# Gated-recurrence decoder: one score product for two segments, the second mirrored, and the first layer's levels one unit later

### What is the reference?

```python
def step(S, xs):
    qc, lfc, kc, vc = xs
    b = jnp.cumsum(lfc, axis=2)
    diff = b[:, :, :, None, :] - b[:, :, None, :, :]
    decay = jnp.exp(jnp.where(causal, diff, -jnp.inf))
    scores = jnp.einsum('bhtk,bhtsk,bhsk->bhts', qc, decay, kc)
    o = (jnp.einsum('bhts,bhsv->bhtv', scores, vc)
         + jnp.einsum('bhtk,bhkv->bhtv', qc * jnp.exp(b), S))
    bC = b[:, :, -1:, :]
    S_new = (jnp.exp(bC[:, :, 0, :])[..., None] * S
             + jnp.einsum('bhsk,bhsv->bhkv', kc * jnp.exp(bC - b), vc))
    return S_new, o
```

### What does the change do?

All levels of a layer but the last now take one product of each head for both segments. The second segment is written in reversed order of tokens, so the sided tile has keys in part 0 and queries in part 1, and a segment 1 score stands below the diagonal where segment 0's stands above. VectorE writes four parts a level in place of two. One masked copy a level goes into a shared tile `both` for five levels, two more part it; the two largest levels are put by ScalarE as before. The score product without decay stays one for each segment, the second with a mirrored copy of the keys that GpSimd makes. The values and the decayed keys of segment 1 are mirrored too. In layer 0 every level from 0 on comes one unit later on TensorE; in layer 1 it stays.

```diff
+MARKED = 5
+SCORES = 2 + len(LEVELS) + 1
+SIDES = 4 * len(LEVELS) + 2
+TAKES = MARKED + 4
...
+        mirrored_keys = at("mirrored_keys", [128, HEADS, SEG], 88960)
-        sided = [at(f"sided{i}", [128, HEADS, SEQ], 105344 + 4096 * i) for i in range(2)]
+        sided = [at(f"sided{i}", [128, 2, HEADS, SEG], 105344 + 4096 * i) for i in range(2)]
+        both = at("both", [128, HEADS, SEG], 81024)
...
+                gp.memset(both[:, :, :], 0.0).then_inc(scores_zeroed, 1)
...
                 gp.wait_ge(decay_done, L + 1)
+                gp.wait_ge(keys_done, 2 * L + 1)
+                gp.tensor_copy(mirrored_keys[:, :, ::-1], keys[:, :, SEG:SEQ]).then_inc(keys_done, 1)
                 for j, half in enumerate(LEVELS + (SEG,)):
...
-                gp.wait_ge(sided_done, 16 * (L + 1))
-                gp.tensor_tensor(kdec[:, :, 0:SEG], sided[1][:, :, 0:SEG], diff[0][:, :, 0:1].broadcast_to([128, HEADS, SEG]), ALU.mult).then_inc(kdec_done, 1)
-                gp.tensor_tensor(kdec[:, :, SEG:SEQ], keys[:, :, SEG:SEQ], diff[0][:, :, SEG:SEQ], ALU.mult).then_inc(kdec_done, 1)
+                gp.wait_ge(sided_done, SIDES * (L + 1))
+                gp.tensor_tensor(kdec[:, :, 0:SEG], sided[1][:, 0, :, :], diff[0][:, :, 0:1].broadcast_to([128, HEADS, SEG]), ALU.mult).then_inc(kdec_done, 1)
+                gp.tensor_tensor(kdec[:, :, SEQ - 1:SEG - 1:-1], keys[:, :, SEG:SEQ], diff[0][:, :, SEG:SEQ], ALU.mult).then_inc(kdec_done, 1)
...
-                    if (it, s) == (4, 0):
-                        put(12)
-                        put(13)
+                    if (it, s) in ((4, 1 - L), (4, 2 - L)):
+                        put(MARKED + s - 1 + L)
                     if (it, s) == (4, 1):
-                        put(14)
-                        put(15)
                         act.wait_ge(end_diff, L + 1)
...
+                    if (it, s) == (4, 3 - L):
+                        put(len(LEVELS))
...
-                def put(i):
-
-                    act.wait_ge(scored, 17 * L + i + 1)
-                    src = bank[4 + i % 4][:, :].rearrange("p (h t) -> p h t", h=HEADS)
-                    if i == 16:
+                def put(j):
+
+                    act.wait_ge(scored, SCORES * L + j + 3)
+                    src = bank[score_bank(j + 2)][:, :].rearrange("p (h t) -> p h t", h=HEADS)
+                    if j == len(LEVELS):
                         act.activation(scores_x[:, :, :], src, ACT.Copy).then_inc(scores_put, 1)
                         return
-                    act.wait_ge(scores_taken, 12 * (L + 1))
-                    half = LEVELS[i // 2 - 1]
+                    act.wait_ge(scores_taken, TAKES * (L + 1))
+                    half = LEVELS[j]
                     for s0 in range(0, SEG, 2 * half):
-                        t = slice(s0 + half, s0 + 2 * half)
-                        done = act.activation(scores[s0:s0 + half, i % 2, :, t], src[s0:s0 + half, :, t], ACT.Copy)
+                        low, high = slice(s0, s0 + half), slice(s0 + half, s0 + 2 * half)
+                        act.activation(scores[low, 0, :, high], src[low, :, high], ACT.Copy)
+                        done = act.activation(scores[high, 1, :, low], src[high, :, low], ACT.Copy)
                     done.then_inc(scores_put, 1)
...
-                    if 0 <= m < 6:
-                        take(2 * m)
-                        take(2 * m + 1)
+                    j = m - 2 + L
+                    if j == -1:
+                        take(0)
+                        take(1)
+                    if 0 <= j < MARKED:
+                        take(j + 2)
+                    if j == MARKED:
+                        part_scores()
...
+                        pieces = ((slice(0, T), slice(0, T)),)
+                        if GROUPS[it] == 2:
+                            pieces = ((slice(0, SEG), slice(0, SEG)), (slice(SEQ - 1, SEG - 1, -1), slice(SEG, SEQ)), (slice(SEQ, T), slice(SEQ, T)))
+                        for dst, src in pieces:
+                            done = dve.tensor_tensor(out[:, dst], bank[in_bank(L, it, r)][:, src], rstd[:, src], ALU.mult)
+                        done.then_inc(bank_read, 1)
...
                 def side(j):
 
                     half = (LEVELS + (SEG,))[j]
-                    e, z, q, k = (t.rearrange("p h (n t) -> p h n t", t=2 * half)
-                                  for t in (diff[j % 2][:, :, :], sided[j % 2][:, :, :], proj[:, 0, :, 0:SEQ], keys[:, :, 0:SEQ]))
+                    last = j == len(LEVELS)
+                    e, q, k = (t.rearrange("p h (n t) -> p h n t", t=2 * half) for t in (diff[j % 2][:, :, :], proj[:, 0, :, 0:SEQ], keys[:, :, 0:SEQ]))
                     if j >= 2:
-                        dve.wait_ge(scored, 17 * L + 2 * j)
+                        dve.wait_ge(scored, SCORES * L + j + 1)
                     if j == 0:
-                        dve.wait_ge(keys_done, L + 1)
+                        dve.wait_ge(keys_done, 2 * L + 1)
                         dve.wait_ge(q_gated, L + 1)
                     if j == 1:
                         dve.wait_ge(decay_done, L + 1)
-                    dve.wait_ge(diff_exp, 16 * L + 2 * j + 1)
-                    dve.tensor_tensor(z[:, :, :, 0:half], e[:, :, :, 0:half], k[:, :, :, 0:half], ALU.mult).then_inc(sided_done, 1)
-                    dve.wait_ge(diff_exp, 16 * L + 2 * j + 2)
-                    dve.tensor_tensor(z[:, :, :, half:], e[:, :, :, half:], q[:, :, :, half:], ALU.mult).then_inc(sided_done, 1)
+                    for which, factor in enumerate((k, q)):
+                        dve.wait_ge(diff_exp, 16 * L + 2 * j + 1 + which)
+                        part = slice(0, half) if which == 0 else slice(half, 2 * half)
+                        if last:
+                            dve.tensor_tensor(sided[j % 2][:, which, :, :].unsqueeze(2), e[:, :, :, part], factor[:, :, :, part], ALU.mult).then_inc(sided_done, 1)
+                            continue
+                        for seg in range(2):
+                            n = SEG // (2 * half)
+                            z = (sided[j % 2][:, which, :, :] if seg == 0 else sided[j % 2][:, which, :, ::-1]).rearrange("p h (n t) -> p h n t", t=2 * half)
+                            dve.tensor_tensor(z[:, :, :, part], e[:, :, n * seg:n * (seg + 1), part], factor[:, :, n * seg:n * (seg + 1), part], ALU.mult).then_inc(sided_done, 1)
+
+                def mask(n):
+                    return consts[:, C_MASK + 128 * n:C_MASK + 128 * (n + 1)].bitcast(i32).unsqueeze(1).broadcast_to([128, HEADS, SEG])
 
                 def take(i):
 
-                    dve.wait_ge(scored, 17 * L + i + 1)
-                    src = bank[4 + i % 4][:, :].rearrange("p (h t) -> p h t", h=HEADS)
-                    if i >= 2:
-                        dve.wait_ge(scores_taken, 12 * L + i - 1)
-                    else:
+                    dve.wait_ge(scored, SCORES * L + i + 1)
+                    src = bank[score_bank(i)][:, :].rearrange("p (h t) -> p h t", h=HEADS)
+                    if i == 0:
                         dve.wait_ge(tables_in, 16)
-                        dve.wait_ge(scores_zeroed, L + 1)
-                    mask = consts[:, C_MASK + 128 * (i // 2):C_MASK + 128 * (i // 2 + 1)].bitcast(i32)
-                    dve.copy_predicated(scores[:, i % 2, :, :], mask.unsqueeze(1).broadcast_to([128, HEADS, SEG]), src).then_inc(scores_taken, 1)
+                        dve.wait_ge(scores_zeroed, 2 * (L + 1))
+                    if i >= 3:
+                        dve.wait_ge(scores_taken, TAKES * L + i)
+                    dst = scores[:, i, :, :] if i < 2 else both[:, :, :]
+                    dve.copy_predicated(dst, mask(max(i - 1, 0)), src).then_inc(scores_taken, 1)
+
+                def part_scores():
+
+                    dve.wait_ge(scores_taken, TAKES * L + MARKED + 2)
+                    for seg in range(2):
+                        dve.copy_predicated(scores[:, seg, :, :], mask(1 + MARKED + seg), both[:, :, :]).then_inc(scores_taken, 1)
 
...
                 def score(i, left, right):
 
-                    if i == 16:
-                        pe.wait_ge(scores_put, 5 * L + 1)
-                    elif i >= 4:
-                        pe.wait_ge(scores_taken, 12 * L + i - 3)
+                    if i >= 4:
+                        pe.wait_ge(scores_taken, TAKES * L + i - 3)
                     elif i == 3:
                         pe.wait_ge(past_copied, L + 1)
                     for h in range(HEADS):
-                        mm = pe.matmul(bank[4 + i % 4][:, 128 * h:128 * (h + 1)], left(h), right(h), start=True, stop=True)
+                        mm = pe.matmul(bank[score_bank(i)][:, 128 * h:128 * (h + 1)], left(h), right(h), start=True, stop=True)
                     mm.then_inc(scored, 1)
 
                 def score_level(j):
 
                     if j < 0:
                         pe.wait_ge(q_gated, L + 1)
```

(52 more changed lines are left out.)

### What does the profiler show before the change?

One profiled execution on the slowest core, in us unless ns is written; L12 is line 12 of the kernel. 1 busy time (PEld: TensorE's weight loads), 2 busy tenths in 40 slices (PEclk: granted clock), 3 DMA queues, 4 the chain that ended last, 5 costly groups with the idle time before them and its releaser, 6 DMA issues.

```text
span 875.6 us, 14673 instructions
## 1 busy us (share of the span) xinstructions
PE 853.2 (97%) x5647; PEld 750.2 (86%) x5647; DVE 679.1 (78%) x811; ACT 567.8 (65%) x691; POOL 175.2 (20%) x151
## 2 busy tenths in 40 slices
PE   6999999999999999999999999999999999999996
PEld 5999999999999999999888777777777777777776
DVE  5876686777765547977686889989898989898964
ACT  6745666545453437636867779687878778787842
POOL 4332065755520122322540000000000000000001
PEclk9999999999999999999999999999999999999998
DMA  8842237555587634423475799999999999999911
GB/s 301 299 139 97 74 124 280 192 188 189 172 327 265 216 127 169 144 97 122 172 251 201 271 394 392 372 360 389 356 393 340 413 323 422 322 416 312 409 64 51
DMA packets 52405, 222.03 MB, mean 254 GB/s; under 512 B 6208, under 2 KB 6336, under 8 KB 51694
## 3 DMA queue, kind: packets, MB, share of 16 engines
q1 hardware_dynamic: 50670, 209.61, 65.5%
q0 software_dynamic: 960, 9.50, 2.9%
q10 hardware_dynamic: 720, 2.18, 0.6%
HBM read 214.25 MB, written 7.47 MB: 253 GB/s over the span
## 4 chain that ended last, share of the span: by engine, by line
PE 91%; ACT 4%; DVE 3%; issue 1%; POOL 1%; DMA 1%; DVEq 0%; ACTq 0%; POOLq 0%
PE bank L1736 41%; PE bank L1432 12%; PE bank L1433 12%; PE bank L1434 12%; PE bank L1461 3%; PE bank L1792 2%; PE bank L1580 2%; PE bank L1517 2%; PE bank L1708 1%; ACT sb_w_hi L561 1%; PE bank L1745 1%; POOL at_square L418 1%; DVE sb_w_lo L1006 1%; DMA sb_raw<-in_in_units_dram 1%; DVE sb_w_lo L959 0%
## 5 line engine op out<-in xcount | busy, mean ns | idle before, releaser
L959 DVE TENSOR_TENSOR sb_w_lo<-sb_raw,sb_w_hi 128x1024 fp32r<-128x1024 f32 (+1 forms) x116 | 169.6, 1463 | 66.8 <-ACT sb_w_hi L561 65.7
L561 ACT ACTIVATE sb_w_hi<-sb_raw 128x1024 fp32r<-128x1024 f32 (+1 forms) x116 | 127.2, 1102 | 122.8 <-PE bank L1434 121.4
L1432 PE MATMUL bank<-at_act_hi,sb_w_hi 128*128 128x264 f32 x672 | 194.1, 289 | 8.1 <-DVE sb_w_lo L959 8.1
L1433 PE MATMUL bank<-at_act_lo,sb_w_hi 128*128 128x264 f32 x672 | 191.5, 285 | 0.0
L1434 PE MATMUL bank<-at_act_hi,sb_w_lo 128*128 128x264 f32 x672 | 191.2, 285 | 0.0
L1736 PE MATMUL bank<-sb_w_hi,at_packed 128*96 128x512 f32 (+1 forms) x768 | 189.5, 375 | 0.4 <-issue 0.2
L1006 DVE TENSOR_TENSOR sb_w_lo<-at_raw_e,sb_w_hi 128x1408 fp32r<-128x1408 f32 (+1 forms) x112 | 159.8, 1447 | 26.1 <-ACT sb_w_hi L629 26.1
L629 ACT ACTIVATE sb_w_hi<-at_raw_e 128x1408 fp32r<-128x1408 f32 (+1 forms) x112 | 139.2, 1244 | 37.5 <-PE bank L1736 37.5
L1006 DVE TENSOR_TENSOR sb_w_lo<-sb_raw,sb_w_hi 128x1408 fp32r<-128x1408 f32 (+1 forms) x104 | 149.8, 1479 | 16.5 <-ACT sb_w_hi L629 16.5
L1736 PEld LDWEIGHTS bank<-sb_w_hi,at_packed 128*96 128x96 f32 x768 | 122.3, 161 | 38.6 <-issue 0.6
L629 ACT ACTIVATE sb_w_hi<-sb_raw 128x1408 fp32r<-128x1408 f32 (+1 forms) x104 | 130.4, 1261 | 32.6 <-PE bank L1736 31.8
(11 more groups left out here) (261 smaller groups left out, 1301.7 us busy)
## 6 DMA issues: line engine op xcount, KB each, us to landing
sb_raw<-in_moe_w_up_dram SPq DMA_DIRECT2D x36, 704.0 KB, 7.2
at_raw_e<-in_moe_w_down_dram SPq DMA_DIRECT2D x49, 512.0 KB, 7.0
at_raw_e<-in_moe_w_gate_dram SPq DMA_DIRECT2D x35, 704.0 KB, 9.1
sb_raw<-in_up_units_dram SPq DMA_DIRECT2D x44, 512.0 KB, 3.3
sb_raw<-in_moe_w_gate_dram SPq DMA_DIRECT2D x29, 704.0 KB, 8.9
sb_raw<-in_in_units_dram SPq DMA_DIRECT2D x39, 512.0 KB, 3.7
sb_raw<-in_moe_w_down_dram SPq DMA_DIRECT2D x39, 512.0 KB, 5.0
at_raw_e<-in_moe_w_up_dram SPq DMA_DIRECT2D x28, 704.0 KB, 6.2
```

The costliest lines, as they stand in the source:

```text
L561: act.activation(w_hi[s][:, 0:kts, :], raw[s][:, 0:kts, :], ACT.Copy).then_inc(hi_done, 1)
L959: dve.tensor_tensor(w_lo[s][:, 0:kts, :], raw[s][:, 0:kts, :], w_hi[s][:, 0:kts, :].bitcast(f32), ALU.subtract).then_inc(lo_done, 1)
L1432: pe.matmul(out[:, 0:T], w_hi[s][:, k, :], hi[:, c, :], start=(c == 0), stop=False)
L1433: pe.matmul(out[:, 0:T], w_hi[s][:, k, :], lo[:, c, :], start=False, stop=False)
```

### How long did it take before?

| what | value |
|---|---|
| median of 3 runs | 876.43 us (876.25 to 877.71) |
| the profiled execution, its own time | 877.75 us |
| its span in the trace | 875.6 us |
| TensorE matmul busy | 853.2 us, 97% of the span |
| VectorE busy | 679.1 us, 78% |
| ScalarE busy | 567.8 us, 65% |
| GpSimd busy | 175.2 us, 20% |
| mean granted TensorE clock | 0.994 |
| chain that ended last | TensorE 91%, line 1461 (score products) 3% |

### What happened to the run time?

Change in run time: -1.1%.

The changed kernel takes 866.95 us (866.76 to 867.34, 4 runs) against 876.34 us (875.45 to 877.71) of the kernel before: ratio 0.9889, 95% interval 0.9875 to 0.9902, 9.4 us faster. The forecast was 861.5 us.

What follows compares the result with a forecast made beforehand. TensorE, running nearly without a pause in the score stage, was taken as the bound. Gains of 12.0, 3.9 and 0.9 us made 16.8 us; less 1.8 us of waits, net 15 us: 861.5 us, range 858.0 to 866.5.

Steps and rivals of the forecast that it cites:

- Seven levels in two layers lose half of their products, 13 of them worth 0.92 us each.: Score stage, both layers: one product of four heads replaces two, half of 16 records; 13 levels give back 12.0 us.
- The stop of 1.97 us before level 0 goes, with its slow clock: 3.9 us for the stop and the level, 0.9 us for the matmuls behind.: First layer: level 0 moves behind the next unit, saving 3.9 us, plus 0.9 us on about eight slow matmuls.
- VectorE's work per unit stays just under TensorE's 3.85 us.: Score stage: VectorE, with four short products but one masked copy a level, stays below TensorE's new 2.93 + 0.92 us.
- Perhaps 0.5 us where the late copy of scores holds back the sample sums.: ScalarE's late score copy delays the sample sums, perhaps 0.5 us, within 1.8 us of waits in all.
- No clock is lost in the likely case.: Score stage: the 15 us net counts 1.8 us of waits; lost clock is named only for the 891 us way.
- the sum: Whole kernel: 16.8 us of gains less 1.8 us of expected waits, net 15 us.
- Waits of 0.1 to 0.7 us at levels of the second layer.: Second layer: TensorE waits 0.1 to 0.7 us at levels without sample products beside them, from slower sides and shorter products.
- The mirrored reads and writes cost nothing.: Second segment's reversed order: the mirrored read and write were given no extra time in the forecast.
- The strongest way to the other side, eight stops with loss of clock and 891 us.: VectorE becomes slower; TensorE stops at about eight levels, 3.9 us each, 31 against 16.8 us; chance of slower 0.04.

### Why the direction was right and the size was not

The main cause of the measured gain is the matmuls left out: the joint product for both segments alone, with the first layer's levels at their old units, took the kernel from 876.38 to 865.21 us. The main cause of the shortfall against the forecast is a new stop of TensorE that the two parts make together: in the first layer TensorE waited 2.41 us for ScalarE's copy of the sample sums and then ran most of the next unit at half rate. VectorE, held back by GpSimd's subtractions, came late, and ScalarE waited for it with that copy behind. With only that copy moved ahead of the late scores the kernel took 863.16 us, and with only the first layer's subtractions of levels 2 to 6 replaced by a memset 863.7 us.

- *Seven levels in two layers lose half of their products, 13 of them worth 0.92 us each.* Right. A level of 8 records stands in the chain with 0.89 to 1.16 us where one of 16 took 1.78 to 1.96 us.
- *The stop of 1.97 us before level 0 goes, with its slow clock: 3.9 us for the stop and the level, 0.9 us for the matmuls behind.* The stop went, but the shift (the first layer's levels one unit later) was worth less. Alone, with two products as before, it gave 2.7 us, and put on top of the joint product it cost 1.7 us (866.95 against 865.21 us). Its worth was read off the kernel before; with the joint product the stop it removes is only 1.10 us at full clock. It was also read off one execution of 877.75 us, 1.3 us above the median that the forecast started from; ten further runs of that kernel had mean granted clocks of 0.994 to 0.997 against its 0.994.
- *VectorE's work per unit stays just under TensorE's 3.85 us.* This is the step that failed. It took VectorE's level as the trace before showed it and one masked copy off, and so put nothing for the time that the copy had covered. A weight split that starts beside one of GpSimd's subtractions ends 1.08 us after it: 2.26 us for 1.23. In the kernel before, two masked copies stood ahead of the split, and it took 1.56 us; the change removes one of them. A level without a free moment cost VectorE 4.49 us after the change, 4.27 us before it, and 3.44 us with the subtractions of levels 2 to 6 replaced by a memset. So VectorE grew slower while TensorE's unit with its level shrank to 3.81 us, and in the first layer VectorE had no free moment from 45.8 to 72 us.
  The Trainium skill, page "SBUF — State Buffer", section "Who interferes with whom", says that a VectorE instruction with two SBUF inputs contends with a GpSimd instruction that reads SBUF. The same page of the Trainium skill, section "SBUF: two separate sides", says that whichever of the two starts first has the shared ports for its whole instruction. The trace agrees: the split (two SBUF inputs) ended 1.08 us behind the subtraction's end, while the bank read, with one input from PSUM, kept its 0.41 us beside it.
- *Perhaps 0.5 us where the late copy of scores holds back the sample sums.* The place was right and the size was five times too small: 2.41 us. With GpSimd's subtractions of levels 2 to 6 replaced by a memset 0.9 us of it was left, so 1.5 us come from the blocking. With the copy moved ahead of the late scores the whole stop was gone, so none of it comes without ScalarE's order.
- *No clock is lost in the likely case.* Wrong: the unit behind the stop ran from 82.21 to 86.94 us, 4.73 us in place of the 2.93 us between two levels of the kernel before (359.65 - 354.94 - 1.78), so 1.8 us more. Stop and slow unit are 4.2 us. With the wait of 1.0 us named below, stops and lost clock come to 5.3 us where 1.8 us were in the sum: 3.5 of the 5.6 us between the 15 us forecast and the 9.4 us measured. The rest was not taken apart. Part of it is likely the execution that the shift was priced on: the two profiled spans, 875.6 and 865.0 us, differ by 10.6 us and the medians by 9.4 us.
- *Waits of 0.1 to 0.7 us at levels of the second layer.* They came to 0.14 us without a matmul from 349 to 396 us; a wait of 1.0 us at the transposes of the values, where VectorE's bank reads were late, was not in the sum. The same wait of 0.97 us stood there with the levels at their old units.
- *The mirrored reads and writes cost nothing.* Borne out: the score product without decay took 275 ns a record with reversed queries and 275 ns without, and VectorE's four 256-column products, two of them written in reverse, took 1.35 us a level, in place of the 1.4 to 1.5 us estimated.
- *The strongest way to the other side, eight stops with loss of clock and 891 us.* It did not come: TensorE never waited for a weight split in that stage, and no wait for a sided tile is among its waits of 0.2 us and more. In the first layer the lateness reached it once, through ScalarE's list.

With the sample sums copied first and the levels shifted, 13.2 us of the forecast 15 us are there. Left are waits of 1.30 and 0.96 us for VectorE at the transposes of the values. That both cures together, the copy first and the subtractions out of the way, would remove the first of them was not tried.

### What carries over to other kernels?

Before you compare an engine's new load with a new, shorter period, look which of its instructions run beside those of another engine that hold them back. An instruction that you remove may have covered such a time, and then what is saved comes back as blocking. Two improvements read off the same trace need not add; here one gave 11.2 us, the other 2.7 us and both 9.4 us. When a stage gets tighter, look in each in-order engine for a short copy that frees a bank and stands behind something that can be late; moving it ahead was worth 3.8 us here.

### What did the runs show of the hardware?

- A stop of TensorE can cost more than its length. After stops of 1.97 and 2.41 us the mean granted clock was 0.74 and 0.64 in the stretch (half rate, 1.2 GHz, in matmuls at 0.22 us start to start, where 0.12 us is full rate); after stops of 0.88, 1.10 and 1.30 us it stayed at 1.00. TensorE had been busy without a pause before each. These are single executions, and the kernel before, with its stop of 1.97 us, had mean granted clocks from 0.994 to 0.997 over ten runs, so they don't show that the length alone decides.
- A VectorE subtraction with both inputs in SBUF is not slowed but held by a GpSimd subtraction: it finished 1.08 us after GpSimd's ended, wherever in it it had started (start at 52.89 us, 1.68 us long, GpSimd's end at 53.49 us; start at 56.79 us, 2.26 us long, GpSimd's end at 57.97 us). A GpSimd memset did not hold it: 1.21 us, started 0.20 us into the memset.
- Reversing the moving operand's columns in an f32 matmul changed nothing in its time, 275 ns a record both ways.
